# Latent attention's softmax sums: copies out of the banks, and reciprocals for two heads together in four pieces

### What does this kernel compute?

```python
kv = einsum('bsr,rhd->bshd', rmsnorm(kv_lat, g_kv), w_ukv)   # 8 heads, 64 + 64
...
s = (einsum('bqhd,bkhd->bhqk', qn_i, k_nope)
     + einsum('bqhd,bkd->bhqk', qp_i, k_pe)) * scale          # 64 + 32 per head
s = where(k_idx <= q_idx, s, -inf)
p = softmax(s, axis=-1).astype(v.dtype)
return einsum('bhqk,bkhd->bqhd', p, v)                        # B 4, S 4096
```

### What does the change do?

When a head's chunk ends, VectorE now copies the results and the sums out of the bank with two copies, for every head. The reciprocal is taken in memory, for both heads of a pair at once (128 partitions), on VectorE in four pieces of 128 columns (chunks 0 and 2, and all of the last pair), or on ScalarE by logarithm and exponential (the other chunks). One product then scales both heads. The pieces and products are items of their own in the order, placed by a modelled clock. That clock has new constants, and with them the places of the builds and of the adaLN matmuls move. The copies need two more buffers, and the map of the memory is laid out anew; the masks move among the constants; a fill of V's ones on GpSimd now waits for a store of a small table.

```diff
-def own_inverse(h, c):
-    return c % 2 == 0 or h >= 6
+def own_inverse(j, c):
+    return c % 2 == 0 or j == 3
...
+TASKS, BANK, LAG = 6, 0.8, 0.2
...
-            t["pe"] += sum(piece_us(p[4]) for p in pieces) + 0.118 * len(masks)
-            t["act"] = max(t["act"], t["pe"] + 0.15) + 0.25 + 0.365 * nb
+            t["pe"] += sum(piece_us(p[4]) for p in pieces) + 0.08 * len(masks)
+            t["act"] = max(t["act"], t["pe"] + 0.15) + 0.18 + 0.425 * nb
...
+        for it in act_next[:1]:
+            order.append(act_next.pop(0))
+            t["act"] += 0.6
...
+        for (h, c, tt_, off, w, qo, first, last) in units[b][1]:
+            if last and h % 2 == 0:
+                while tasks and tasks[0][0][1:3] <= (h // 2 if c >= 2 else h // 2 - 1, (c + 2) % 4):
+                    task()
         order.append(("back", b))
...
+                t["dve"] = max(t["dve"], t["pe"] + 0.1) + 1.38
+                t[e] = t["dve"] + 0.1
+                if e == 1:
+                    j = h // 2
+                    if own_inverse(j, c):
+                        tasks += [(("inv", j, c, q), 0.9) for q in range(4)]
+                    else:
+                        act_next += [("ln", j, c), ("exp", j, c)]
+                    tasks.append((("fin", j, c), 0.7))
...
-        elif builds and h // 2 + 1 >= builds[0][0][0] and n >= 1:
-            pc, dc = builds[0][1:3]
-            if t[pb] <= t["pe"] + 1.2 and max(t["dve"], t["pe"] + pc + 0.1) + dc <= t["pe"] + pc + room:
-                build(pb)
+            elif builds and h // 2 + 1 >= builds[0][0][0] and n >= 1 and len(tasks) < TASKS:
+                pc, dc = builds[0][1:3]
+                if t[pb] <= t["pe"] + BANK and max(t["dve"], t["pe"] + pc + 0.1) + dc <= t["pe"] + pc + n * 1.45:
+                    build(pb)
+        while tasks and t["dve"] <= t["pe"] + LAG and not (tasks[0][0][0] == "fin" and ("exp",) + tasks[0][0][1:] in act_next):
+            task()
...
-                if c == 0 and e == 0:
-                    if h >= 2:
-                        dve.wait_ge(sem["y_scaled"], at("y_scaled", h - 1, 3))
-                    dve.tensor_copy(out=yt, in_=PS(0)).then_inc(sem["y_moved"], tick("y_moved", h, c))
-                    dve.wait_ge(sem["y_moved"], at("y_moved", h, c))
-                    dve.reciprocal(out=rr[hy, :], in_=yt[hs, :]).then_inc(sem["recip"], tick("recip", h, c))
-                    dve.wait_ge(sem["recip"], at("recip", h, c))
-                    y_scale(h, c, yt)
-                elif own_inverse(h, c):
-                    dve.reciprocal(out=rr[hy, :], in_=PS(e)[hs, :]).then_inc(sem["recip"], tick("recip", h, c))
-                    dve.wait_ge(sem["recip"], at("recip", h, c))
-                    y_scale(h, c, PS(e))
-                else:
-                    dve.tensor_copy(out=yt[hy, :], in_=PS(e)[hy, :]).then_inc(sem["y_moved"], tick("y_moved", h, c))
-                    if e == 1:
-                        dve.wait_ge(sem["inverse"], at("inverse", h - 1, c))
-                        dve.wait_ge(sem["y_moved"], at("y_moved", h, c))
-                        tt(Qe[h // 2][:, cs], yt, rr, ALU.mult).then_inc(sem["y_scaled"], tick("y_scaled", h, c))
+                dve.tensor_copy(out=yt[c % 2][hy, :], in_=PS(e)[hy, :]).then_inc(sem["y_moved"], tick("y_moved", h, c, 0))
+                dve.tensor_copy(out=sums[c % 2][hy, :], in_=PS(e)[hs, :]).then_inc(sem["y_moved"], tick("y_moved", h, c, 1))
+
+            def y_inverse(j, c, q):
+                if q == 0:
+                    dve.wait_ge(sem["y_moved"], at("y_moved", 2 * j + 1, c, 1))
+                sq = sums[c % 2][:, 128 * q:128 * q + 128]
+                dve.reciprocal(out=sq, in_=sq).then_inc(sem["recip"], tick("recip", j, c, q))
+
+            def y_scale(j, c):
...
+                tt(Qe[j][:, 512 * c:512 * c + 512], yt[c % 2], sums[c % 2], ALU.mult).then_inc(
+                    sem["y_scaled"], tick("y_scaled", j, c))
...
-                act.activation(out=rr[hy, :], in_=PS(e)[hs, :], func=AF.Ln).then_inc(sem["ln_sum"], tick("ln_sum", h, c))
+            def sum_ln(j, c):
+                sb = sums[c % 2]
+                act.wait_ge(sem["y_moved"], at("y_moved", 2 * j + 1, c, 1))
+                act.activation(out=sb, in_=sb, func=AF.Ln).then_inc(sem["ln_sum"], tick("ln_sum", j, c))
```

More of the change, by code:

```diff
@@ L31 @@
 AT = {
-    "wx": 0, "tabX": 7168, "qt": 15360, "cons": 24576, "rs1": 30720, "kt0": 32768, "rt1": 39936,
-    "wkvxf": 41984, "rr": 59392, "rt": 63488, "xst": 79872, "ada0": 112640, "wuf": 145408, "P": 157696,
-    "rh": 166912, "sq1": 171008, "wu": 187392, "tabO": 193536, "rown": 201728, "masks": 209920, "kvn": 51200,
[6 rows of a table removed]
+    "tabX": 0, "rs1": 8192, "wx": 10240, "wkvxf": 17408, "xst": 40960, "rown": 73728, "ada0": 81920,
[7 rows of a table added]
 }
@@ L133, in idle_bank, with task @@
         return pb, n - k - 1
-    ada_next = [4]
+    ada_next = 4
+    tasks = []
+    act_next = []
+    def task():
+        it, cost = tasks.pop(0)
+        t["dve"] = max(t["dve"], t["pe"]) + cost
+        order.append(it)
     for k in range(len(units) + LA):
@@ L168, in mla_order @@
             if last:
-                if c == 0 and e == 0:
-                    t["dve"] = max(t["dve"], t["pe"] + 0.1) + 0.7
-                    t[e] = t["dve"] + 0.1
-                    t["dve"] += 4.2
-                elif own_inverse(h, c):
-                    t["dve"] = max(t["dve"], t["pe"] + 0.1) + 4.2
-                    t[e] = t["dve"] + 0.1
-                else:
-                    t["act"] += 0.65 if e == 0 else 1.3
-                    t["dve"] = max(t["dve"], t["pe"] + 0.1) + 0.7
-                    t[e] = t["dve"] + 0.1
-                    if e == 1:
-                        t["dve"] = max(t["dve"], t["act"]) + 0.75
@@ L182, in mla_order @@
-        pb, n = idle_bank(b)
[L183 to L193, removed]
-        elif builds and h // 2 + 1 >= builds[0][0][0] and n >= 1:
-            pc, dc = builds[0][1:3]
-            if t[pb] <= t["pe"] + 1.2 and max(t["dve"], t["pe"] + pc + 0.1) + dc <= t["pe"] + pc + room:
-                build(pb)
@@ L198, in mla_order @@
-    assert not builds and ada_next[0] == 12
+                t["dve"] = max(t["dve"], t["pe"] + 0.1) + 1.38
[7 more added lines that the diff above has]
+                    tasks.append((("fin", j, c), 0.7))
+        pb, n = idle_bank(b)
@@ new lines, in mla_order @@
+        if pb is not None:
+            h, c = units[b][1][-1][:2]
+            if ada_next < 12 and ada_next - 4 <= (h + c / 4.0 - 0.7) and c in (2, 3) and n >= 3 and \
+                    max(t["dve"], t[pb]) <= t["pe"] + 0.3:
+                order.append(("ada", ada_next, pb))
+                ada_next += 1
+                t["pe"] += 1.15
+                t["dve"] = max(t["dve"], t["pe"] + 0.1) + 0.25
+                t[pb] = t["dve"] + 0.1
+            elif builds and h // 2 + 1 >= builds[0][0][0] and n >= 1 and len(tasks) < TASKS:
+                pc, dc = builds[0][1:3]
+                if t[pb] <= t["pe"] + BANK and max(t["dve"], t["pe"] + pc + 0.1) + dc <= t["pe"] + pc + n * 1.45:
+                    build(pb)
@@ L199, in mla_order @@
+        while tasks and t["dve"] <= t["pe"] + LAG and not (tasks[0][0][0] == "fin" and ("exp",) + tasks[0][0][1:] in act_next):
+            task()
+    while tasks:
+        task()
+    assert not builds and ada_next == 12
     return order
@@ L315, in cons @@
             cb[0] += (n * (2 if dt == BF16 else 4) + 31) // 32 * 32
-            assert cb[0] <= AT["cons"] + 6144
+            assert cb[0] <= AT["cons"] + 3072
             return v
@@ L353, in build_program @@
         ada0 = [V(AT["ada0"] + i * 8192, BF16, 8 * 512, [8, 512]) for i in range(4)]
-        wtab = V(AT["rr"], F32, 384)
+        wtab = V(AT["wtab"], F32, 384)
         wkvb = V(AT["P"], BF16, 8 * (KVC + QC), [8, KVC + QC])
@@ L363, in build_program @@
         tabX = V(AT["tabX"], F32, T)
-        masks = V(AT["masks"], BF16, 3 * 128, [3, 128])
+        masks = cons(BF16, 3 * 128, [3, 128])
         wuq = V(AT["wu"], BF16, 2 * 1024, [2, 1024])
@@ L383, in build_program @@
         Pt = [V(AT["P"] + i * 1024 * UNIT, BF16, 512 * UNIT) for i in range(NP)]
-        rr = V(AT["rr"], F32, 512)
-        yt = V(AT["rr"] + 2048, F32, 512)
+        sums = [V(AT["rr"] + 2048 * i, F32, 512) for i in range(2)]
+        yt = [V(AT["rr"] + 4096 + 2048 * i, F32, 512) for i in range(2)]
         ho = V(AT["ho"], BF16, 8 * T, [8, T])
@@ L434, in ff2_bank @@
             return 2 + it2 % 5 if hf == 3 else 4 + it2 % 3
[L436 to L441, removed]
         def acc_before():
@@ L459, in acc_before @@
                         if last:
-                            held[h % 2] = inverse_done(h, c)
+                            held[h % 2] = [("y_moved", h, c, 1)]
             return out, held
@@ L875, in pe_program @@
                         if it < 4:
-                            pe.wait_ge(sem["y_scaled"], at("y_scaled", 7, 3))
```

(58 more changed lines are left out.)

### Where does the old version spend its time?

How to read it: one execution, slowest core, us unless ns; L and a number is a source line. 1 busy time by engine, 2 the same in 40 slices (tenths; PEclk the granted TensorE clock), 3 DMA queues, 4 the chain that set the end, 5 groups by cost and what they waited for, 6 DMA issues and landing times.

```text
span 1347.1 us, 20324 instructions; the slowest of 8 cores (1340.8 to 1347.1 us)
## 1 busy us (share of the span) xinstructions
PE 1243.2 (92%) x6698; PEld 575.2 (43%) x6698; DVE 635.5 (47%) x863; ACT 638.0 (47%) x813; POOL 218.8 (16%) x181
## 2 busy tenths in 40 slices
PE   0699998988979999999899999999999999999997
PEld 0244444444434553333344444444444444444445
DVE  4287646646565324444422223664444443444357
ACT  1377877878767615777622222773013103202343
POOL 2132455200035102010143321010000000000000
PEclk9798999999999999999999999999999999999999
DMA  9992945220282306020056623368233206000015
GB/s 169 214 160 40 208 98 122 33 32 1 36 115 70 48 1 55 1 28 1 1 55 105 104 43 53 125 89 131 32 40 55 32 0 94 2 0 1 1 63 188
DMA packets 97505, 89.12 MB, mean 66 GB/s; under 512 B 37200, under 2 KB 83072, under 8 KB 97280
## 3 DMA queue, kind: packets, MB, share of 16 engines
q0 software_dynamic: 72640, 51.03, 28.8%
q1 hardware_dynamic: 24768, 36.81, 8.8%
HBM read 127.02 MB, written 8.41 MB: 101 GB/s over the span
## 4 chain that ended last, share of the span: by engine, by line
PE 79%; DVE 9%; issue 5%; DMA 3%; ACT 2%; POOL 0%; DVEq 0%; another core or an unknown queue 0%; ACTq 0%; POOLq 0%
PE psb L466 79%; DMA arena<-ada_w 3%; DVE arena L1209 3%; DVE arena L988 2%; DVE arena L985 1%; DVE arena L1120 1%; ACT arena L1512 1%; DVE arena L1205 1%; DVE arena L1122 1%; ACT arena L1520 0%; DVE arena L991 0%; POOL arena L1675 0%; ACT arena L1523 0%; DVE arena L1203 0%
## 5 line engine op out<-in xcount | busy, mean ns | idle before, releaser
L466 PE MATMUL psb<-arena 128*128 128x512 bf16 (+5 forms) x6698 | 1243.2, 349 | 96.7 <-DMA arena<-ada_w 31.6
L466 PEld LDWEIGHTS psb<-arena 128*128 128x128 bf16 (+2 forms) x6698 | 575.2, 99 | 764.5 <-issue 220.0
L1512 ACT ACTIVATE arena<-psb 128x1536 bf16<-128x1536 f32 (+1 forms) x182 | 255.1, 1449 | 66.6 <-PE psb L466 65.4
L988 DVE TENSOR_TENSOR arena<-psb,arena 128x512 f32<-128x512 f32 (+2 forms) x212 | 139.1, 659 | 267.0 <-PE psb L466 182.1
L1643 ACT ACTIVATE arena<-psb 128x512 f32<-128x512 f32 x128 | 76.4, 597 | 300.6 <-PE psb L466 298.9
L985 DVE SCALAR_TENSOR_TENSOR arena<-psb,arena 128x512 f32<-128x512 f32 (+1 forms) x168 | 121.9, 726 | 134.5 <-PE psb L466 134.5
L988 DVE TENSOR_TENSOR arena<-arena 128x512 bf16<-128x512 f32 (+2 forms) x155 | 111.6, 720 | 149.1 <-ACT arena L1643 130.4
L1589 ACT ACTIVATE arena<-psb,arena 128x512 f32<-128x512 f32 x48 | 33.0, 687 | 113.9 <-PE psb L466 113.9
L1561 ACT ACTIVATE arena<-psb 128x512 bf16<-128x512 f32 x128 | 66.1, 603 | 38.7 <-PE psb L466 38.7
L1765 POOL TENSOR_TENSOR arena<-arena 128x512 bf16<-128x512 f32 x32 | 40.4, 1266 | 184.3 <-DVE arena L988 184.3
L1600 ACT ACTIVATE arena<-arena 128x512 bf16<-128x512 f32 (+1 forms) x72 | 41.6, 581 | 53.0 <-DVE arena L985 53.0
(11 more groups left out here) (67 smaller groups left out, 342.3 us busy)
## 6 DMA issues: line engine op xcount, KB each, us to landing
arena<-w_ff POOLq DMA_DIRECT2D x16, 1024.0 KB, 14.9
arena<-ada_w POOLq DMA_DIRECT2D x12, 1024.0 KB, 17.5
arena<-xo SPq DMA_DIRECT2D x16, 512.0 KB, 7.1
arena<-xo SPq DMA_DIRECT2D x4, 2048.0 KB, 9.1
out<-arena SPq DMA_DIRECT2D x12, 512.0 KB, 3.1
arena<-xo POOLq DMA_DIRECT2D x4, 1024.0 KB, 27.0
arena<-xs POOLq DMA_DIRECT2D x4, 1024.0 KB, 36.3
arena<-xs SPq DMA_DIRECT2D x8, 512.0 KB, 4.8
```

The costliest lines, as they stand in the source:

```text
L466: return pe.matmul(out, lhsT=lhsT, rhs=rhs, start=first, stop=last)
L988: return dve.tensor_tensor(out=out, in0=in0, in1=in1, op=op)
L1512: act.activation(out=Pt[k % NP][:, 0:512 * nb], in_=psum_all[:, 512 * sb:512 * (sb + nb)], func=AF.Exp, scale=SC_MLA).then_inc(sem["exp"], ...
```

### How long did it take before?

| | before |
|---|---|
| median of 3 runs | 1350.13 us (1348.65 to 1350.98) |
| the profiled execution: its own time | 1348.67 us |
| its span on the slowest core | 1347.1 us (cores 1340.8 to 1347.1) |
| mean granted TensorE clock of that core | 0.984 |
| busy: TensorE matmul | 1243.2 us (92%) |
| busy: VectorE, ScalarE | 635.5 us, 638.0 us (47% each) |
| chain that ended last: TensorE, VectorE | 79%, 9% of the span |

### What happened to the run time?

Run time went down by 0.89%.

| | before | after |
|---|---|---|
| runs | 1348.65 to 1350.98 us (4 runs) | 1337.03 and 1338.69 us |
| ratio after / before, 95% interval | | 0.9911 [0.9887, 0.9935] |
| span of the slowest core | 1347.1 us (core 6) | 1335.5 us (core 1) |
| first to last start of an exponential of the MLA stage, that core | 127.2 to 459.1 us | 128.7 to 446.2 us |
| the same on core 0 | 129.1 to 457.7 us | 129.9 to 444.0 us |

The same kernel, timed again on the chip of the first experiments, took 0.9849 [0.9804, 0.9893] of the kernel before, which ran there at 1351.11 to 1360.47 us.

The account below looks back on a forecast made before the run. TensorE was taken as busiest in the latent-attention stage, held up by VectorE's hold on banks and queue. Of 28.8 us of waits 19 go, 5 return to exponentials, leaving 14: 1336 us, range 1325 to 1348.

Parts of the forecast that it names:

- the sign: Whole kernel: faster by over 0.2% with a chance of 0.80, within 0.2% 0.09, slower 0.11.
- VectorE's total is not the limit: Latent-attention stage: VectorE, busy 187.36 of 330 us, limits by holding a bank, about 4.1 us, and a place in its queue.
- VectorE's sum hardly moves: VectorE's reciprocals, copies and products in the latent-attention stage: 96 us before, 89 us after.
- build copies stood in the queue behind reciprocals: Latent-attention stage: TensorE waits 6.4 and 5.1 us for build copies queued behind reciprocals; about half of the 11.5 goes.
- the logarithm's 4.0 us go, and 9 of the 13.3 us behind products: TensorE's waits in latent attention: 4.0 us for ScalarE's logarithm reading the bank vanish, and about 9 of 13.3 for products.
- 5 us are given back to exponentials: Latent-attention stage: some gain turns into waits for ScalarE's exponentials, 263 us in sum, close behind TensorE; 5 us given back.
- my sum: TensorE's waits in latent attention: 28.8 us, of which 19 us go and 5 us return as waits for exponentials.
- my 14 us: Net gain forecast for the latent-attention stage: 19 us of waits removed, less 5 us given back.
- The way to a slower kernel: Latent-attention stage: late builds and twice the copies between them cost TensorE some 18 us more at heads' starts, near 1354 us.
- the stages behind keep the gain: Stages after latent attention are bound by TensorE and so keep the 14 us gained.

Follow-up runs that it names:

- the first experiments: Four kernels taking the change apart coarsely, run on one chip against the kernel before (1351.11 to 1360.47 us): ratios 1.0358, 0.9896, 0.9867 and, the changed kernel again, 0.9849.

### Why was the prediction right in its time and wrong in its mechanism?

The main cause of the 12 us: the changed kernel makes VectorE's reciprocals for two heads in one instruction on 128 partitions. A reciprocal of 512 columns takes 3.353 us there and took 3.354 us on 64, so ten do the work of twenty. The 33 us saved (31.6 with the reciprocals cut into pieces) are about what the added copies cost (44 us for 64, where 11 us went to copies before), and the copies bring both sums together in memory. With the old places of the builds and one whole reciprocal straight behind the odd head's copies, so with the halving alone beside the copies, the kernel took 0.9932 [0.9917, 0.9946] of the time before: 9.2 of the 12 us. With the same copies and one reciprocal for each head it took 1.0015 [0.9976, 1.0054]. The latent-attention stage, in the mean of the eight cores, shrank from 328.7 us to 316.8 by the halving and to 314.7 in the changed kernel; with one reciprocal for each head it took 329.8.

- Forecast: 1336 us, 1325 to 1348. Measured: 1337.03 and 1338.69 us, a ratio of 0.9911. The time and the sign were right.
- The step that VectorE's total is not the limit, but the time that it holds a bank and a place in its queue. As for the bank this failed. The release of the bank after 1.4 instead of 4.1 us earned nothing by itself (the ratio of 1.0015 above); and with the reciprocal read straight from the bank, so released late, the kernel ran at 1347.41 and 1352.11 us, no better and no worse. The release takes away a wait, and its copies put as much back. The queue was the half that held: what helped was to take every second reciprocal out of it. That VectorE was busy for 187 of 330 us misled me: its work comes in clumps at the heads' ends, and there a single in-order queue is full, whatever the mean says.
- The step that VectorE's sum hardly moves, from 96 to 89 us. True as a balance: VectorE was busy for 187.41 us of the stage and is for 186.19. But it hid the cause, which is one of the terms that cancel. With the copies and twice the reciprocal work, 80 short pieces in the same places, the kernel took 1.0117 [1.0097, 1.0137]. Two terms were too small as well: pieces of 128 columns take 924 ns, not the quarter of 3.354 us, and the 16 products 1249 ns, not 0.7 us. They come to 35.5 and 20.0 us where I had 34 and 11; the products took no less before, 20.4 us where I had 18, since the ten whose operands both lay in memory took 0.94 us and more.
- The step that build copies stood in the queue behind reciprocals, for 11.5 us, of which shorter pieces would take half. Wrong, and a misreading of the lines: TensorE waited 26 times for these copies, 25 times for some 0.5 us or less, where a reciprocal takes 3.354, and each time VectorE had sat idle for 0.73 us or more when the copy could begin, so TensorE waited for the copy itself. With a third line of build copies that my sum left out (1.6 us) these waits were 13.1 us and are 11.4. One whole reciprocal in place of four pieces took 0.9867 [0.9791, 0.9944] of the time before, beside 0.9849 [0.9804, 0.9893] for the changed kernel on the same chip: no difference that these runs can show.
- The step that the logarithm's 4.0 us go, and 9 of the 13.3 us behind products. Only 10.0 of the 13.3 were for products of heads, the rest for those of rotary builds, which stay. So TensorE waited 14.0 us for heads' banks and waits 7.0 us for their copies: 7.0 us gone instead of 13.
- The step that 5 us are given back to exponentials. They weren't: TensorE's waits for exponentials were 3.4 us and are 1.7. ScalarE wasn't as close behind as its sum suggested.
- What my sum lacked is TensorE's clock. In the kernel before a run of waits at the change of the pair of heads, 6.4 us in all between 394.6 and 404.1 us, was followed by a stretch at a granted clock of 0.77, and of 0.57 from 405 to 410 us, near the lower of its two levels (1.2 GHz, 0.5 of full speed); the changed kernel holds 1.00 in the same stretch. So it is on every core: 0.77 to 0.97 before, 1.00 after. In the stage of the slowest cores the mean rose from 0.98 to 0.99, and TensorE's busy time fell by 3.7 us. The halving doesn't need this: the kernel with the copies and the halving alone has a stretch at 0.67, from 390 to 400 us on its slowest core. First the kernel before, then the changed one:

```profile
400.00:415.00 15.00, 11.87 (x51) 5.15 (x52) 8.31 (x10) 6.67 (x5) 9.36 (x5) 0.77 0.51 122
```

```profile
400.00:415.00 15.00, 14.58 (x107) 7.19 (x106) 8.43 (x13) 13.23 (x10) 10.80 (x7) 1.00 0.53 129
```

So two errors cancelled: too much expected of the waits (14 us net, where TensorE's idle time fell by 10.75), and the clock left out. The rows of the clock and the 10.75 us are from the slowest cores, and they are not the same core; on core 0 of both kernels the stretch between first and last exponential fell by 14.5 us, on core 1 by 10.4, and in the mean of all eight by 14.0. That this equals my 14 us is luck of those two errors.

- The way to a slower kernel, at 1354 us, was that the new order forces builds late. The danger was real where banks are held long: with the new places of the builds and the old reciprocals the kernel took 1.0358 [1.0275, 1.0442]. With the new copies it didn't come: the changed kernel's waits for build copies fell. With these copies and the old places two of three runs, 1335.5 us, were as quick as the changed kernel. The new places are therefore no source of the gain that could be shown.
- The step that the stages behind keep the gain held but for a little: of 14.4 us in the stage on the slowest cores 11.6 are left. The stage began 1.5 us later, on a different core; the rest I haven't traced.

Open is what the halving would earn without the early release: in this kernel the sums of two heads lie in two banks, and no kernel that joined them without copies was tried. Nor is it settled whether pieces and their places earn anything: the halving alone took 1337.11 to 1339.86 us, the changed kernel 1337.03 and 1338.69, and the intervals of their ratios overlap.

The lanes fit the Trainium skill: "VectorE: DVE Perf Modes", in "Why `tensor_reduce` can't reduce along partition axis", calls each of the 128 partition lanes an independent pipeline. The rows agree: 3.354 us on 64 partitions, 3.353 on 128 for 512 columns; copies out of a bank took 688 and 692 ns.

### What carries over to other kernels?

Before placing or cutting a slow VectorE instruction, see whether it fills all partitions: here a half-empty one cost the same (3.354 and 3.353 us), and joining two paid for the copies that brought them together. An early release of a bank wasn't a gain by itself (ratio 1.0015) where the engine that released it had to do the extra copies; count the work that stands in its queue just there, not its mean load. An order fitted to a model in which banks are released early cost 3.6% where they were held longer, so the two must be changed together. And before a wait is put down to a queue, look at whether the engine sat idle when the awaited instruction began: 26 waits for build copies, 11.5 us, were read here as a queue and were the copies' own time.

### What did the runs show of the hardware?

The product of two buffers in memory took 689 ns in one stretch of the changed kernel and 1905 ns in another. VectorE's row of 300 to 370 us, where GpSimd did no tensor operation, and then that of 200 to 300, where GpSimd was busy with 16:

```profile
L994 DVE TENSOR_TENSOR arena<-arena 128x512 bf16<-128x512 f32 x4 | 2.8, 689 | 0.2
```

```profile
L994 DVE TENSOR_TENSOR arena<-arena 128x512 bf16<-128x512 f32 x4 | 7.6, 1905 | 0.2
```

One of them in the timeline, beside the operation of GpSimd that had begun 0.09 us before it. It ends 0.54 us after that operation does:

```profile
217.01 2.36 POOL L1724 TENSOR_TENSOR arena<-arena 128x1024 f32<-128x1024 f32 x1
217.10 2.81 DVE L994 TENSOR_TENSOR arena<-arena 128x512 bf16<-128x512 f32 x1
```

The Trainium skill, "SBUF — State Buffer", in "SBUF: two separate sides", states that a VectorE operation with two SBUF inputs and a GpSimd operation that reads SBUF exclude each other, and that the later one waits for the whole of the other. The trace agrees with it in the main, by 2.81 against 0.69 us; after the whole of the other a product should take its 0.69 us, and this one ended 0.54 after it, where times of GpSimd are rough. Products that read one operand from a bank weren't touched: 26 of them took a mean of 689 ns over the whole stage. Before, 16 of the 26 products that scale the heads had an operand in a bank and 10 had none; now all 16 have none. At 1249 ns they come to 20.0 us, 9 more than my sum had.
